# VectorE subtracts gate and up weights in one instruction of 2048 columns, and GpSimd's half of the subtraction is dropped

## The edit

VectorE's instruction for up's low part becomes one for gate and up together, of 2048 columns, and GpSimd's loop over the chunks goes. The two semaphores `g_lo_made` and `u_lo_made` become one, `gu_low_made`, which TensorE waits for ahead of the third term. SP no longer waits for `g_lo_made`.

```diff
             def load_expert(g, i, chunk):
-                sp.wait_ge(s["g_lo_made"], g - RING + 1)
                 sp.wait_ge(s["wd_lo_made"], g - RING + 1)
                 load(66 + i, a["w_exp"][chunk])
...
-            pool.wait_ge(s["npass_made"], 1)
-            passes = pool.value_load(npass[0:1, 0:1], min_val=1, max_val=3)
-            with pool.Fori(0, passes) as p:
-                with pool.Fori(0, NE * C1 // RING) as q:
-                    for i in range(RING):
-                        pool.wait_ge(s["eg_hi_made"], p * (NE * C1) + RING * q + i + 1)
-                        nc.gpsimd.tensor_tensor(gu_lo[:, i % 2, 0], slot[:, (66 + i) % RING, 0, :],
-                                                gu_hi[:, i % 2, 0].bitcast(F32), ALU.subtract).then_inc(s["g_lo_made"], 1)
...
                             if q == 2:
-                                pe.wait_ge(s["g_lo_made"], g0 + c + 1)
-                                pe.wait_ge(s["u_lo_made"], g0 + c + 1)
+                                pe.wait_ge(s["gu_low_made"], g0 + c + 1)
...
                     dve.wait_ge(s["eg_hi_made"], g + 1)
-                    v.tensor_tensor(gu_lo[:, i % 2, 1], slot[:, (66 + i) % RING, 1, :], gu_hi[:, i % 2, 1].bitcast(F32),
-                                    ALU.subtract).then_inc(s["u_lo_made"], 1)
+                    v.tensor_tensor(gu_lo[:, i % 2], slot[:, (66 + i) % RING, 0:2, :], gu_hi[:, i % 2].bitcast(F32),
+                                    ALU.subtract).then_inc(s["gu_low_made"], 1)
```

## The program it belongs to

```
def swiglu(h, wg, wu, wd):
    return (jax.nn.silu(h @ wg) * (h @ wu)) @ wd
...
    logits = (h @ p['router'][j]).astype(jnp.float32)
    top_v, top_i = lax.top_k(logits, TOP_K)
    gates = jax.nn.softmax(top_v, axis=-1)
    w_e = jnp.einsum('btk,btke->bte', gates, jax.nn.one_hot(top_i, N_EXPERTS, dtype=jnp.float32))
    out = jnp.zeros(x.shape, jnp.float32)
    for e in range(N_EXPERTS):
        out = out + w_e[..., e:e + 1] * swiglu(h, p['e_gate'][j, e], p['e_up'][j, e], p['e_down'][j, e]).astype(jnp.float32)
```

## The kernel as it stood

| | |
|---|---|
| runs of the kernel before | 2299.76, 2313.24, 2317.76 us |
| span of the profiled execution | 2312.9 us |
| TensorE: matmuls / weight loads busy | 2140.5 us (93%) / 1840.2 us (80%) |
| VectorE busy | 1614.9 us (70%) |
| ScalarE busy | 1041.1 us (45%) |
| GpSimd busy | 803.4 us (35%) |
| bytes moved | 466.61 MB, mean 202 GB/s |

### One profiled run, no edit

One profiled execution on the slowest core, in us unless ns is written; L12 is line 12 of the kernel. 1 busy time (PEld: TensorE's weight loads), 2 busy tenths in 40 slices (PEclk: granted clock), 3 DMA queues, 4 the chain that ended last, 5 costly groups with the idle time before them and its releaser, 6 DMA issues.

```text
span 2312.9 us, 35293 instructions
## 1 busy us (share of the span) xinstructions
PE 2140.5 (93%) x13204; PEld 1840.2 (80%) x13204; DVE 1614.9 (70%) x2067; ACT 1041.1 (45%) x1481; POOL 803.4 (35%) x333
## 2 busy tenths in 40 slices
PE   7999998899989999987998998999999989999897
PEld 5767775799977777756897897988978879788796
DVE  2446533477734464333897997989979889799797
ACT  1434211233313342112574674656756656476474
POOL 2000001354400000000564664655646456366463
PEclk9999998999999999987899999999999999999999
DMA  7323111344433221112697796977968859679594
GB/s 261 118 75 120 55 55 67 117 165 163 164 121 132 85 112 55 55 67 75 245 332 268 285 345 229 339 286 270 345 237 329 329 222 336 258 291 337 223 332 172
DMA packets 44961, 466.61 MB, mean 202 GB/s; under 512 B 5752, under 2 KB 6008, under 8 KB 7392
## 3 DMA queue, kind: packets, MB, share of 16 engines
q1 hardware_dynamic: 42192, 458.67, 53.4%
q0 software_dynamic: 2704, 7.03, 0.9%
HBM read 462.66 MB, written 3.02 MB: 201 GB/s over the span
## 4 chain that ended last, share of the span: by engine, by line
PE 40%; issue 30%; POOL 22%; DVE 4%; ACT 2%; POOLq 1%; DMA 0%; DVEq 0%
POOL w_gu_lo L413 22%; PE ps L457 12%; PE ps L602 7%; PE ps L621 2%; PE ps L798 2%; PE ps L802 2%; PE ps L805 2%; PE ps L821 1%; PE ps L823 1%; PE ps L822 1%; PE ps L716 1%; PE ps L703 1%; PE ps L700 1%; PE ps L492 1%; PE ps L586 1%
## 5 line engine op out<-in xcount | busy, mean ns | idle before, releaser
L413 POOL TENSOR_TENSOR w_gu_lo<-ring,w_gu_hi 128x1024 fp32r<-128x1024 f32 x224 | 662.5, 2958 | 623.5 <-ACT w_gu_hi L1275 623.5
L1774 DVE TENSOR_TENSOR w_gu_lo<-ring,w_gu_hi 128x1024 fp32r<-128x1024 f32 x224 | 577.2, 2577 | 25.4 <-ACT w_gu_hi L1275 25.4
L1275 ACT ACTIVATE w_gu_hi<-ring 128x2048 fp32r<-128x2048 f32 x224 | 430.6, 1922 | 4.3 <-issue 1.0
L1777 DVE TENSOR_TENSOR w_down_lo<-ring,w_down_hi 128x1024 fp32r<-128x1024 f32 x224 | 379.1, 1693 | 0.0
L908 PEld LDWEIGHTS ps<-w_gu_hi,hg_hi 128*128 128x128 f32 x1792 | 248.4, 194 | 18.4 <-issue 1.8
L908 PE MATMUL ps<-w_gu_hi,hg_hi 128*128 128x256 f32 x1792 | 257.1, 287 | 1.5 <-DVE hg_lo L1758 1.5
L908 PE MATMUL ps<-w_gu_lo,hg_hi 128*128 128x256 f32 x1792 | 252.0, 283 | 5.0 <-DVE w_gu_lo L1774 4.2
L908 PE MATMUL ps<-w_gu_hi,hg_lo 128*128 128x256 f32 x1792 | 254.2, 285 | 0.0
L1280 ACT ACTIVATE w_down_hi<-ring 128x1024 fp32r<-128x1024 f32 x224 | 236.8, 1057 | 0.4 <-PE ps L927 0.3
L908 PEld LDWEIGHTS ps<-w_gu_lo,hg_hi 128*128 128x128 f32 x1792 | 231.0, 192 | 6.5 <-issue 5.5
L908 PEld LDWEIGHTS ps<-w_gu_hi,hg_lo 128*128 128x128 f32 x1792 | 234.3, 194 | 0.0
(11 more groups left out here) (370 smaller groups left out, 3005.1 us busy)
## 6 DMA issues: line engine op xcount, KB each, us to landing
ring<-in_w_exp SPq DMA_DIRECT2D x224, 1536.0 KB, 8.4
ring<-in_w_mix SPq DMA_DIRECT2D x44, 1536.0 KB, 6.9
ring<-in_w_ffn SPq DMA_DIRECT2D x22, 1536.0 KB, 6.6
rel_table<-rel_row POOLq DMA_DIRECT2D x8, 256.0 KB, 8.5
const<-in_const SPq DMA_DIRECT2D x1, 1186.0 KB, 8.8
x<-in_xT SPq DMA_DIRECT2D x1, 1152.0 KB, 5.3
out_yT<-x POOLq DMA_DIRECT2D x1, 1152.0 KB, 4.5
out_a_wkv<-state POOLq DMA_DIRECT2D x4, 128.0 KB, 2.0
```

What stands on the lines that cost most here:

```text
L413: nc.gpsimd.tensor_tensor(gu_lo[:, i % 2, 0], slot[:, (66 + i) % RING, 0, :], gu_hi[:, i % 2, 0].bitcast(F32), ALU.subtract).then_inc(s["g ...
L1275: fn(gu_hi[:, i % 2], slot[:, (66 + i) % RING, 0:2, :], ACT.Copy).then_inc(s["eg_hi_made"], 1)
L1774: v.tensor_tensor(gu_lo[:, i % 2, 1], slot[:, (66 + i) % RING, 1, :], gu_hi[:, i % 2, 1].bitcast(F32), ALU.subtract).then_inc(s["u_lo_made ...
L1777: v.tensor_tensor(wd_lo[:, i % 4], slot[:, (66 + i) % RING, 2, :], wd_hi[:, i % 4].bitcast(F32), ALU.subtract).then_inc(s["wd_lo_made"], 1)
```

## Expected

The prediction took PE's loop as the bound, stalled by VectorE taking turns with GpSimd. Stalls 67, scatter 7 and expert 0's head 1 made 75 us: 2313 - 75 = 2238 us, range 2220 to 2264.

## On the chip

The kernel now needs 3.3% less time.

The changed kernel takes 2234.27 us in the median of four runs (2233.62 to 2235.52), against 2313.84 us before (2299.76 to 2317.76): the ratio is 0.9674, with a 95% interval of 0.9644 to 0.9704. The forecast was 2238, in a range of 2220 to 2264. The span of the profiled execution fell from 2312.9 to 2232.9 us.

A forecast was written before the change was run, and what follows sets the result against it.

The forecast's parts named there:

- What bounds the kernel: Experts' stage: PE's pace 4.36 us a chunk, VectorE's 4.55, taking turns with GpSimd; PE stalls some 20 times.
- VectorE's new round: VectorE per chunk: wide instruction 2.26, down 1.13, two small ones 0.40, together 3.79 us (3.63 to 3.95).
- The stalls in the loops and at the experts' ends: Experts' stage: of 70.7 us over undisturbed rounds, 67 us go.
- The pieces 104.64 and 15.88: Stall-free round of PE: 24 chunks of 4.36 us take 104.64 us, the end with the gather 15.88 us.
- the head of expert 0: Expert 0's start, without scatter but with the same standing still: put at 1 us saved.
- Earlier slots: Ring slots freed 1.15 us earlier, transfers begin earlier; SP's dropped wait, covered by the other, costs and brings nothing.
- The scatter: VectorE's additions begin 1.0 us earlier, PE's wait shrinks from 3.4 to 2.4 us, seven times: 7 us.
- the 3.7 us: Part of the 70.7 us excess, in the scatter at experts' heads, not counted as VectorE's and expected to stay.
- the forecast's own rival on the clock: PE's half-speed windows behind the scatter go or shorten, giving 12 and 4 us more, down to 2222; chance 0.12.
- the 75 us: Total forecast saving: 67 us stalls, 7 us scatter, 1 us head of expert 0.
- The transfers: Rival: memory transfers become the bound at 352 GB/s, 4.47 us a chunk, at most 21 us more, 2259; chance 0.10.

The follow-up runs named there:

- The spare subtraction on GpSimd: Changed kernel plus, per chunk, a GpSimd subtraction of 1024 columns on constants into a tensor nobody reads: 2532.67 us, ratio 1.0946 to the kernel before.
- The kernel with 256 spare columns: Changed kernel plus, per chunk, a GpSimd subtraction of 256 columns on constants into a tensor nobody reads: 2234.54 us, ratio 0.9656 to the kernel before.
- two halves: Changed kernel, but VectorE makes gate's and up's low parts in two instructions of 1024 columns each: 2234.76 us, ratio 0.9658 to the kernel before.

## Afterwards

### Why the prediction was right, step by step

**What bounds the kernel.** Right: PE's pace of 4.36 us, and VectorE just above it. The spare subtraction on GpSimd brought the stalls back with nothing else changed, and between 256 and 512 columns VectorE's round passes PE's (4.28 and 4.43 us).

**VectorE's new round.** Forecast 3.79 us, by the changed kernel's starts 3.74: the wide instruction costs 2.21 us from start to start, not 2.26. The Trainium skill ("VectorE: DVE Perf Modes", in the section on the errata) gives 2291 ns for an addition of 2048 columns, by formula and as measured there; the subtraction here takes 2293 in the median, which agrees.

**The stalls in the loops and at the experts' ends.** Forecast 67 us; they are all gone, no wait for `e_act` is left. By the chunk starts of the trace an expert's fourth chunk takes 4.46 us and every one behind it up to the end 4.36, and each end 15.87. The pieces 104.64 and 15.88 held to a tenth. Outside the seven scatters the gain is 67.6 us, against the 68 of the forecast (67, and 1 at the head of expert 0, which measures 1.1). About 44 of them are PE's waits, 38.9 us for `e_act` and 5.0 for low parts of gate and up, one of which, 0.8 us, was GpSimd's; the prediction says that PE never waited for it. The other 23 or so are PE's clock behind these waits, which the forecast took in with the chunk starts. One thing the prediction doesn't say: nearly half of the 67 us, 32, stood in the three chunks right behind an expert's fourth. In expert 4 of the kernel before these took 5.60, 7.04 and 5.50 us. VectorE comes late from its additions there, so its lag need not add up first; that is the likely reason, and no run tests it.

**Earlier slots cost and bring nothing.** Right, by the kernel with slots freed later, and by the one with half of gate's columns on GpSimd, in which SP still waits for `g_lo_made`.

**The scatter.** The wait was forecast to shrink from 3.4 to 2.4 us and measures 2.35; the waits gave 7.6 us in all, forecast 7.

**What was mis-sized** is the 3.7 us that the forecast counted as staying, "in the scatter" of the longer heads. They were PE's clock: stretches of half speed that were 6.8 us long in three experts (14.0 us at a mean of 0.76). They became short or went, and PE's busy time in the seven heads fell from 66.56 to 61.72 us, 4.8 us, of which 1.1 in expert 4, where a short one went. That is the forecast's own rival on the clock, which came true for a third of its 16 us. With it the 75 us become 80. The forecast is off by less than 4 us because this term is small beside the stalls, not because it was understood.

**The transfers.** The rival did not come. In an undisturbed loop 363 GB/s are now moved over 40 us, with the DMA engines busy at 95%, and over all large loads the time to landing is still 8.3 us in the median:

```profile
1600.00:1640.00 40.00, 40.00 (x285) 37.64 (x284) 35.10 (x38) 30.02 (x37) 0.00 (x0) 1.00 0.95 363
```

The Trainium skill ("SBUF — State Buffer", in the section on its two sides) gives about 358 GB/s from memory to one core, as half of what two get together. By that the pace would be just out of reach; here, where one core runs, the measurement decides. But this is near the next limit: 363 GB/s at 95% would be 382 at full share, by which a chunk takes 4.1 us, an estimate from that row.

### What to carry to other kernels

A helper engine helps only if it works beside the other one. Where VectorE's two-input operations and GpSimd's reads of SBUF meet, the duration of an instruction shows it: the same shape at 1.21 and at 3.1 us, ending its own working time (1.08 or 1.09 us here) behind the other's end. Then the helper's turn, as far as it falls into such instructions, counts with VectorE's own round against the pace of the bottleneck: a share that fits under it cost nothing here, and one that didn't cost a stall every few rounds and PE's full clock behind it. And ask of each instruction in a strict order who waits for what stands behind it: moving two of them behind eight short additions brought another 18 us.

### What the runs showed of the hardware that was not expected

- The turn-taking goes both ways: a GpSimd subtraction of 16 columns (0.22 us) stood still for 2.33 us in the median behind VectorE. A fill on GpSimd of 1008 columns (0.94 us) did neither stand still nor hold VectorE up (1.24 against 1.22 us). The Trainium skill ("SBUF — State Buffer", in the section on its two sides) has an exclusive lock for a GpSimd operation that reads SBUF against a VectorE one with two SBUF inputs; both findings agree with it.
- The length of PE's wait does not alone decide on the clock. In the kernel with half of gate's columns on GpSimd PE waited up to 2.9 us at the scatter, longer than the 2.35 of the changed kernel, and kept its full clock in six of seven; of the changed kernel's seven, two did. Two rows of that kernel, first and second scatter:

```profile
1247.70:1260.27 12.57, 9.09 (x43) 6.31 (x42) 8.63 (x13) 3.19 (x4) 2.84 (x1) 0.86 0.67 250
1388.87:1400.23 11.36, 7.80 (x43) 5.40 (x42) 8.72 (x13) 3.19 (x4) 2.84 (x1) 1.00 0.71 264
```

The kernel with 256 spare columns, with waits up to 2.9 us too, did the same. It isn't chance from run to run either: in the kernels with two halves, with the fill and with the late slots, whose waits at the scatter (16.4 to 16.9 us in all) are those of the changed kernel, it was again the fourth and sixth scatter that kept the full clock (10.8 to 10.9 us from chunk 1 to chunk 2, against 11.9 to 12.3). What decides instead was not tried and stays open.
